# Neighbourhood attention in units of four rows by sixteen columns of queries

## The edit

The 32 units are cut otherwise: each is four grid rows by sixteen columns of queries (still 64 queries of four heads) against a block of 8 or 11 rows by 32 columns of keys, 256 keys in half of the units and 352 in the others. Scores, `soft`, exponent, `divide`, turns and products run over these widths; a unit has 4 or 6 turned blocks in place of 8, and 8 or 12 products in place of 16.

For that, the scaled queries are written to a buffer of their own in the new order, the values are first copied into four windows of 32 columns (by VectorE for the first tile, by GpSimd for the second), and there are tables for three kinds of column group, with and without a row mask. The row masks, and the column masks of the second tile, are added by GpSimd. Each bias load is cut from 4 transfers into 16; two of the loads' flips by TensorE are 3 matmuls of 384 columns in place of 4 of 480.

```diff
+Q_ROWS, Q_COLS, KEY_COLS = 4, 16, 32
+KEY_ROW0, KEY_ROWS, TABLE_ROW0 = (0, 0, 4, 8), (8, 11, 11, 8), (4, 0, 0, 0)
+KEY_COL0, COL_KIND, KIND_AT = (0, 8, 24, 32), (0, 1, 1, 2), (16, 8, 0)
...
     def load_bias(self, sp, i):
         for p in range(2):
             for hh in range(2):
-                view = bass.AP(tensor=self.rpb.tensor, offset=i * (4 * head) + (2 * p + hh) * head,
-                               ap=[[1, COLS_W], [RPB_W, REL_R], [1, COLS_W]])
...
+                for rr in range(Q_ROWS):
+                    at = (4 * i + 2 * p + hh) * head + rr * RPB_W + RPB_PAD - Q_COLS
+                    view = bass.AP(tensor=self.rpb.tensor, offset=at, ap=[[1, Q_COLS], [RPB_W, TABLE_ROWS], [1, RAW_COLS]])
...
     def turn_bias(self, pe, i):
-        for n in range(4):
-            last = self.nc.tensor.matmul(self.core.bank(4 + n, 480), self.flip, self.bias[i][:, n * 480:(n + 1) * 480],
+        for n in range(3):
+            last = self.nc.tensor.matmul(self.core.bank(4 + n, 384), self.flip, self.raw[i][:, n * 384:(n + 1) * 384],
...
+    def gather_v(self, engine, i, j):
+        v = self.tile(QKV2["v"] + i)[:, :, KEY_COL0[j]:KEY_COL0[j] + KEY_COLS]
+        part = self.windows[i][:, j * ROWS * KEY_COLS:(j + 1) * ROWS * KEY_COLS].rearrange("p (r c) -> p r c", c=KEY_COLS)
+        engine.tensor_copy(part, v).then_inc(self.gathered, 1)
...
+    def mask_rows(self, pool, i):
+        lines = KINDS * 2 * TABLE_ROWS
+        self.nc.gpsimd.tensor_tensor(self.inner[i].rearrange("p (r c) -> p r c", c=KEY_COLS),
+                                     self.edge[i].rearrange("p (r c) -> p r c", c=KEY_COLS),
+                                     self.rows.unsqueeze(2).to_broadcast([P, lines, KEY_COLS]), ALU.add).then_inc(self.row_masked, 1)
+    def gpsimd(self, pool, pw, last):
+        pw.wait_product(pool, 1)
+        pool.wait_ge(self.bias_ready, 1)
+        self.mask_rows(pool, 0)
+        last[0].wait_product(pool, last[1])
+        pool.wait_ge(self.taken, self.all_taken)
+        pool.wait_ge(self.gathered, COL_GROUPS)
+        for j in range(COL_GROUPS):
+            self.gather_v(self.nc.gpsimd, 1, j)
+        pool.wait_ge(self.bias_ready, 2)
+        raw = self.raw[1].rearrange("p (r c) -> p r c", c=RAW_COLS)
+        for kind, at in enumerate(KIND_AT):
+            self.nc.gpsimd.tensor_tensor(self.kind_of(self.edge[1], kind), raw[:, :, at:at + KEY_COLS],
+                                         self.col_mask(kind, P, 2 * TABLE_ROWS, KEY_COLS), ALU.add).then_inc(self.col_masked, 1)
+        pool.wait_ge(self.col_masked, KINDS)
+        self.mask_rows(pool, 1)
...
         def score(n):
-            k = self.z[:, (QKV2["k"] + i) * T:(QKV2["k"] + i + 1) * T]
+            i, r, j = self.unit(n)
+            keys = self.tile(QKV2["k"] + i)[:, KEY_ROW0[r]:KEY_ROW0[r] + KEY_ROWS[r], KEY_COL0[j]:KEY_COL0[j] + KEY_COLS]
+            queries = self.queries[i][:, (COL_GROUPS * j + r) * COLS_W:(COL_GROUPS * j + r + 1) * COLS_W]
...
+                out = core.ps[to, g // 2 * BANK:g // 2 * BANK + self.keys(n)]
+                last = nc.tensor.matmul(out, queries[rows], keys[rows], start=True, stop=True)
...
         def soft(n):
+            if j == 0 and r == 1:
+                dve.wait_ge(self.row_masked, i + 1)
+            elif i and j == 0 and r == 0:
+                dve.wait_ge(self.col_masked, KINDS)
+            table, keys = (self.inner if r in (1, 2) else self.edge)[i], self.keys(n)
...
         self.na.take_bias(dve, own, 1)
+        dve.wait_ge(self.na.q_ready, 2)
+        for j in range(COL_GROUPS):
+            self.na.gather_v(vector, 0, j)
         evict(23)
```

More of the change, by code:

```diff
@@ L1687 @@
 RPB_W = REL_C + 2 * RPB_PAD
+Q_ROWS, Q_COLS, KEY_COLS = 4, 16, 32
+ROW_GROUPS, COL_GROUPS = ROWS // Q_ROWS, COLS_W // Q_COLS
+TABLE_ROWS, RAW_COLS = 12, 48
+KEY_ROW0, KEY_ROWS, TABLE_ROW0 = (0, 0, 4, 8), (8, 11, 11, 8), (4, 0, 0, 0)
+KEY_COL0, COL_KIND, KIND_AT = (0, 8, 24, 32), (0, 1, 1, 2), (16, 8, 0)
+TABLE = TABLE_ROWS * KEY_COLS
+KINDS = len(KIND_AT)
 CONV = 31
@@ L1700, in second_gains, with __init__ @@
         column(name, by_tile(a[name][0]), 2)
-def row_start(r):
-    return min(max(r - NA_KR // 2, 0), ROWS - NA_KR)
 class Neighbourhood:
-    SIGNALS = ("flip_loaded", "raw_loaded", "flipped", "bias_ready", "q_ready", "nv_turned", "nv_ready",
+    SIGNALS = ("flip_loaded", "raw_loaded", "flipped", "bias_ready", "col_masked", "row_masked", "q_ready", "gathered", "nv_turned", "nv_ready",
                "scores_ready", "max_ready", "exp_ready", "p_ready", "p_turned", "pT_ready", "pv_done",
                "out_gated", "na_dve_own")
-    def __init__(self, core, sb, c_in, rpb, z, mix, raw, flip):
+    def __init__(self, core, sb, c_in, rpb, z, mix, queries, pad, consts):
@@ L1714, in __init__ @@
         self.core, self.nc, self.c_in, self.rpb, self.z, self.mix = core, core.nc, c_in, rpb, z, mix
         scratch = core.at("na_scratch", [P, 9 * T], B_HI)
[L1716 to L1719, removed]
+        n = self.n_table = KINDS * 2 * TABLE
@@ new lines, in __init__ @@
+        late = core.at("na_tables", [P, 2 * n], B_HI + 9 * T * 4)
+        self.n_raw = 2 * TABLE_ROWS * RAW_COLS
+        self.raw = [pad[:, 0:self.n_raw], core.work[:, n:n + self.n_raw]]
+        self.edge = [pad[:, 0:n], late[:, 0:n]]
+        self.inner = [core.work[:, 0:n], late[:, n:2 * n]]
+        self.flip, self.cols, self.rows = consts[:, 0:P], consts[:, P:P + KINDS * KEY_COLS], \
+            consts[:, P + KINDS * KEY_COLS:P + KINDS * KEY_COLS + KINDS * 2 * TABLE_ROWS]
+        self.v = [scratch[:, 2 * i * T:2 * (i + 1) * T] for i in range(2)]
@@ L1720, in __init__, with signals @@
         self.probs, self.pT = scratch[:, 4 * T:7 * T], scratch[:, 7 * T:9 * T]
+        self.windows = [z[:, 0:2 * T], core.at("na_windows", [P, 2 * T], B_HI + 9 * T * 4 + 2 * n * 4)]
+        self.queries = queries
         self.col = sb("na_col", [P, 2 * 8])
[L1723 to L1726, removed]
+    def signals(self, sems, taken, all_taken, gated):
+        self.taken, self.all_taken, self.gated = taken, all_taken, gated
+        (self.flip_loaded, self.raw_loaded, self.flipped, self.bias_ready, self.col_masked, self.row_masked, self.q_ready,
+         self.gathered, self.nv_turned, self.nv_ready, self.scores_ready, self.max_ready, self.exp_ready, self.p_ready,
@@ L1727, in signals, with unit, keys, tile @@
          self.p_turned, self.pT_ready, self.pv_done, self.out_gated, self.dve_own) = sems
+    @staticmethod
+    def unit(n):
+        i, rest = divmod(n, ROW_GROUPS * COL_GROUPS)
+        return (i, *divmod(rest, COL_GROUPS))
+    @staticmethod
+    def keys(n):
+        return KEY_ROWS[Neighbourhood.unit(n)[1]] * KEY_COLS
+    def tile(self, n):
+        return self.z[:, n * T:(n + 1) * T].rearrange("p (r c) -> p r c", c=COLS_W)
     def load_constants(self, sp):
-        sp.dma_start(self.flip, self.c_in["flip"]).then_inc(self.flip_loaded, 16)
@@ L1731, in load_constants @@
-        sp.dma_start(self.edge, self.c_in["edge"]).then_inc(self.flip_loaded, 16)
+        for dst, name in ((self.flip, "flip"), (self.cols, "na_cols"), (self.rows, "na_rows")):
+            sp.dma_start(dst, self.c_in[name]).then_inc(self.flip_loaded, 16)
     def load_bias(self, sp, i):
@@ L1737, in load_bias @@
             for hh in range(2):
-                view = bass.AP(tensor=self.rpb.tensor, offset=i * (4 * head) + (2 * p + hh) * head,
-                               ap=[[1, COLS_W], [RPB_W, REL_R], [1, COLS_W]])
-                dst = self.bias[i][hh * COLS_W:(hh + 1) * COLS_W, p * self.n_bias:(p + 1) * self.n_bias]
-                sp.dma_start(dst.rearrange("p (r c) -> p r c", c=COLS_W), view).then_inc(self.raw_loaded, 16)
+                for rr in range(Q_ROWS):
+                    at = (4 * i + 2 * p + hh) * head + rr * RPB_W + RPB_PAD - Q_COLS
+                    view = bass.AP(tensor=self.rpb.tensor, offset=at, ap=[[1, Q_COLS], [RPB_W, TABLE_ROWS], [1, RAW_COLS]])
+                    first = hh * COLS_W + rr * Q_COLS
+                    dst = self.raw[i][first:first + Q_COLS, p * self.n_raw // 2:(p + 1) * self.n_raw // 2]
+                    sp.dma_start(dst.rearrange("p (r c) -> p r c", c=RAW_COLS), view).then_inc(self.raw_loaded, 16)
@@ L1743, in turn_bias @@
     def turn_bias(self, pe, i):
-        pe.wait_ge(self.flip_loaded, 32)
-        pe.wait_ge(self.raw_loaded, 64 * i + 64)
-        for n in range(4):
-            last = self.nc.tensor.matmul(self.core.bank(4 + n, 480), self.flip, self.bias[i][:, n * 480:(n + 1) * 480],
+        pe.wait_ge(self.flip_loaded, 48)
+        pe.wait_ge(self.raw_loaded, 256 * i + 256)
+        for n in range(3):
+            last = self.nc.tensor.matmul(self.core.bank(4 + n, 384), self.flip, self.raw[i][:, n * 384:(n + 1) * 384],
@@ L1756, in turn_v, with take_v @@
+    def turn_v(self, pe, i, half):
+        pe.wait_ge(self.gathered, 4 * i + 2 * half + 2)
+        for t in range(TT):
+            at = (TT * half + t) * P
```

(127 more changed lines are left out.)

## The program it belongs to

```python
GRID_W, NA_HEADS, NA_HEAD_DIM, NA_ROWS, NA_COLS = 64, 8, 32, 8, 16
def neighborhood_attention(q, k, v, rpb):
    rows = S // GRID_W
    row_start = jnp.clip(r - kh // 2, 0, rows - kh)
    row_idx = row_start[:, None] + jnp.arange(kh)[None, :]
    col_start = jnp.clip(c - kw // 2, 0, GRID_W - kw)
    col_ok = (c[None, :] >= col_start[:, None]) & (c[None, :] < col_start[:, None] + kw)
    ...
    s = jnp.einsum('brqhd,brjkhd->bhrqjk', qg, kband) * (dh ** -0.5)
    bias = rpb[:, idx_r, idx_c]
    s = jnp.where(col_ok[None, None, None, :, None, :], s + bias[None], -jnp.inf)
    p = jax.nn.softmax(s.reshape(B, H, rows, GRID_W, kh * GRID_W), axis=-1)
    out = jnp.einsum('bhrqjk,brjkhd->brqhd', p, vband)
```

## Baseline

| | before |
|---|---|
| median of 3 runs (lowest, highest) | 3276.08 us (3274.20, 3278.11) |
| span of the profiled execution | 3276.3 us |
| busy PE, DVE, ACT, POOL over the span | 3194.9, 2128.7, 1243.1, 1578.4 us |
| the loop of attention units, from the first `soft` to the last matmul of values | 1558.1 to about 1649.6 us |
| granted TensorE clock in it | 1.00 of full speed |

### One profiled run, no edit

One profiled execution on the slowest core, in us unless ns is written; L12 is line 12 of the kernel. 1 busy time (PEld: TensorE's weight loads), 2 busy tenths in 40 slices (PEclk: granted clock), 3 DMA queues, 4 the chain that ended last, 5 costly groups with the idle time before them and its releaser, 6 DMA issues. The chain is left out here.

```text
span 3276.3 us, 43168 instructions
## 1 busy us (share of the span) xinstructions
PE 3194.9 (98%) x16024; PEld 2539.6 (78%) x16024; DVE 2128.7 (65%) x2677; ACT 1243.1 (38%) x2368; POOL 1578.4 (48%) x1676
## 2 busy tenths in 40 slices
PE   8999999999999999999999999999999999999998
PEld 6777887888888887877677688877768778788776
DVE  5444233866666668873855666759445988887888
ACT  4333123422222224323853645554345622322324
POOL 3222333566666653332044155644516267877884
PEclk9999999999999999999999999999999999999999
DMA  3010111111111111112012011134122211111114
GB/s 104 28 28 27 39 40 48 46 52 52 52 52 52 52 50 43 46 43 57 9 39 52 21 33 30 39 103 126 29 40 84 94 46 52 48 56 52 49 46 148
DMA packets 333891, 172.32 MB, mean 53 GB/s; under 512 B 78336, under 2 KB 325632, under 8 KB 333696
## 3 DMA queue, kind: packets, MB, share of 16 engines
q1 hardware_dynamic: 330352, 161.30, 17.4%
q10 hardware_dynamic: 3344, 8.39, 0.7%
HBM read 161.26 MB, written 8.39 MB: 52 GB/s over the span
## 5 line engine op out<-in xcount | busy, mean ns | idle before, releaser
L256 POOL TENSOR_TENSOR ff_lo<-ff_raw,ff_hi 128x256 fp32r<-128x256 f32 x242 | 228.5, 946 | 271.2 <-ACT ff_hi L235 261.9
L488 POOL TENSOR_TENSOR first_lo<-cf_raw,first_hi 128x256 fp32r<-128x256 f32 x242 | 240.0, 1005 | 116.0 <-ACT first_hi L481 114.9
L280 PE MATMUL psum_all<-h_hi,ff_hi 128*128 128x512 f32 x576 | 235.6, 409 | 9.6 <-DVE h_lo L731 3.7
L488 POOL TENSOR_TENSOR ff_lo<-ffp_raw,ff_hi 128x256 fp32r<-128x256 f32 x194 | 169.8, 881 | 142.9 <-ACT ff_hi L481 142.9
L280 PE MATMUL psum_all<-h_hi,ff_lo 128*128 128x512 f32 x576 | 226.5, 393 | 0.0
L280 PE MATMUL psum_all<-h_lo,ff_hi 128*128 128x512 f32 x576 | 226.1, 393 | 0.0
L247 POOL CAST ff_hi<-ff_raw 128x256 fp32r<-128x256 f32 x116 | 55.9, 482 | 320.5 <-PE psum_all L280 305.4
L481 ACT ACTIVATE first_hi<-cf_raw 128x256 fp32r<-128x256 f32 x242 | 100.1, 417 | 269.7 <-PE psum_all L527 253.2
L2680 DVE TENSOR_TENSOR x_resid<-x_resid,psum_all 128x1024 f32<-128x1024 f32 x112 | 136.8, 1221 | 93.4 <-PE psum_all L527 92.8
L256 POOL TENSOR_TENSOR out_lo<-out_raw,out_hi 128x256 fp32r<-128x256 f32 x120 | 117.4, 981 | 158.4 <-ACT out_hi L235 151.3
L527 PE MATMUL psum_all<-ff_hidden_hi,ff_hi 128*128 128x512 f32 x480 | 186.9, 389 | 3.8 <-DVEq L2687 2.7
(11 more groups left out here) (624 smaller groups left out, 9329.7 us busy)
## 6 DMA issues: line engine op xcount, KB each, us to landing
ff_raw<-w_in_dram SPq DMA_DIRECT2D x104, 256.0 KB, 2.9
cf_raw<-ffn_w_up_dram SPq DMA_DIRECT2D x82, 256.0 KB, 2.9
cf_raw<-ffn_w_down_dram SPq DMA_DIRECT2D x52, 256.0 KB, 2.7
ffp_raw<-w_up_dram SPq DMA_DIRECT2D x41, 256.0 KB, 2.7
ffp_raw<-w_down_dram SPq DMA_DIRECT2D x41, 256.0 KB, 2.7
out_raw<-w_out_dram SPq DMA_DIRECT2D x32, 256.0 KB, 2.7
out_raw<-w_in_dram SPq DMA_DIRECT2D x32, 256.0 KB, 2.9
out_raw<-ca_wo_dram SPq DMA_DIRECT2D x32, 256.0 KB, 2.7
```

The lines of the kernel that those rows point to most:

```text
L256: self.nc.gpsimd.tensor_tensor(self.lo[slot][:, :], self.raw[raw][:, at:at + 2 * P], self.hi[slot][:, :].bitcast(F32), ALU.subtract).then_ ...
L280: last = self.nc.tensor.matmul(out[:, n:n + step], wt[slot][:, w], x[:, a], start=(k == 0 and m == 0), stop=(k == self.kts - 1 and m == 2))
L488: self.nc.gpsimd.tensor_tensor(lo, self.source(u, c), hi.bitcast(F32), ALU.subtract).then_inc(self.split_done, 1)
```

## A guess before measuring

No engine alone but a ring of TensorE and VectorE, ScalarE close behind, was taken to bound the kernel; 26 us from 32 units, 2 from the loop's ends, less small costs, summed to about 26 us: 3250 us, 3243 to 3259 (8 in 10).

## Measured

The edit saved 0.59% of the run time.

The changed kernel takes 3254.84 us (median of 4 runs, 3253.02 to 3257.36) against 3275.14 us before (median of 4, the three known before and one more). The ratio is 0.9941, 95% interval 0.9927 to 0.9955: 15 to 24 us less.

The account below looks back on a forecast made before the run.

Parts of the forecast that it names:

- GpSimd's masks: Beside the loop's first units, on an engine idle before: they may slow VectorE by 1 or 2 us.
- ahead of the loop: Before the first units: shorter flips win 2 to 3 us in all; against it, the bias load lands some 2 us late.
- a ring of TensorE and VectorE: In the loop, `soft`, `divide`, turns, products, scores, next `soft`: 5.25 us for two units falls to 3.5; 1.8 us each said.
- bias and row maximum (`soft`) to `divide`: Ring step on VectorE, `soft` and its reciprocal: from 1.42 us to 1.0.
- `divide` to turns: Ring step, VectorE's `divide` until TensorE's turns start: from 1.07 us to 0.75.
- turns to products: Ring step on TensorE: turns go from 8 blocks to 5, from 1.02 us to 0.64.
- products to scores: Ring step on TensorE: products go from 16 to 10, from 0.58 us to 0.37.
- scores to the next `soft`: Ring step, TensorE's scores and a hop releasing the next `soft`: from 1.16 us to about 0.75.
- the ends: The loop's two ends, beside its 32 units: they give another 2 us.
- strongest way to a loss: GpSimd's chain several times slower beside VectorE, second tile late, loop stands still 30 us: 3282 us; slower at all 0.03.
- TensorE's two flips of bias tables: Ahead of the loop: a quarter fewer matmuls, a fifth fewer columns each, from 3.38 to about 2.0 us.
- The bias load in 16 transfers: Second bias load, ahead of the loop: 4 transfers become 16 at 0.4 us each, landing some 2 us after the flip's present start.

## Looking back

### Why the prediction was right, and where it fell short

Forecast were 3250 us, between 3243 and 3259; measured 3254.84. The direction and the main cause were right. The gain was 20 us where about 26 were forecast (the forecast's own terms add up to 26 to 28), and the shortfall is more than one term. Against the forecast, GpSimd's masks cost about 5 us more, and the loop without them gave about 4 less; ahead of the loop about 1 us more was won. Another 2 us of the profiled gain lie behind the loop, in unchanged code and within the spread between runs: they are luck.

**The main cause of the gain: fewer keys in a unit.** The forecast said that the loop's 32 units run in a ring of TensorE and VectorE, with ScalarE close behind, that every step of it shrinks as the mean width falls from 512 to 304 keys, and that 2.62 us a unit become about 1.8. Measured were, undisturbed, 2.03 us for units of 352 keys and 1.56 to 1.78 for units of 256. The steps came near their forecast sizes: as means over both widths, bias and row maximum (`soft`) to `divide` 0.98 us (1.0 forecast), `divide` to turns 0.74 (0.75), turns to products 0.70 (0.64), products to scores 0.42 (0.37), scores to the next `soft` 0.81 (0.75). That the width does it was shown on the old kernel: with its units cut from 512 to 256 keys and nothing else rebuilt, they took 1.56 to 1.75 us, and the loop fell from 91.3 to 60.4 us.

Whether the ring sets the period, as forecast, or TensorE alone was not separated by a run. In wide units TensorE's steps leave no gap: by starts they take 1.02, 1.02 and 0.58 us before, which is the whole 2.62, and 0.75, 0.81 and 0.47 in units of 352 keys, which is the whole 2.03, while the trace shows its turns released by VectorE's divide at the same time. That VectorE counts too is seen where the divides of the first units were written in a slower form: three units then followed each other by 2.28, 2.33 and 2.09 us, where the plain form without the late masks took 2.02, 2.22 and 1.92.

**The loop's sum.** Forecast were 26 us for the units and 2 for the ends. With the masks that GpSimd adds beside the first units (the second tile's) left out, the loop fell from 91.3 to 67.5 us, 23.8 of these 28. From the first unit's products to the last's, a unit took 60.0 us / 31 = 1.94 on average, against 81.4 / 31 = 2.63 before; the forecast of 1.8 holds for undisturbed units only. About 1 us of the difference lies where TensorE turns the second tile's values between units: products there follow by 3.05, 2.53, 3.05 and 2.53 us, 3.0 more than four units of 2.03, and the kernel before lost 2.0 in the same place. The rest was not traced to single steps.

**The step that was mis-sized: GpSimd's masks beside the first units.** They "may slow VectorE by 1 or 2 us", it was said. They cost 6.6 us: without them the loop took 67.5 us in place of 74.1. The kernel took 3248.38 us in place of 3254.84; against the kernel before, timed beside each, 24 to 35 us less in place of 15 to 24. Two pairs of divides took 3.40 and 3.61 us in place of 0.62, 5.8 us in excess, each pair ending just behind a mask; done twice, the masks held four pairs, and the loop took 80.0 us. A share on top is TensorE's clock: kept waiting, it was busy 1.48 us of six, the granted clock went from 1.00 to 0.50, and the first 352-key scores took 1.38 us to the next step, with 0.75 in the units at full clock. Hold and clock were not taken apart by a run. By the starts in the two traces, counted from the first `soft`, the turns behind the second held pair came 4.6 us later than without the masks, and the products of the unit two on, when the clock was back, 6.2 us later; so about 1.6 us were lost at the low clock, an estimate.

**How the hold works.** Of VectorE's instructions beside the masks only the plain divides were held; `soft`, which reads its scores from PSUM, ran at 0.41 us in the middle of a mask, and the same division written with a sum output beside it took 0.48 us under the masks, brought the loop to 68.6 us and kept the clock at 1.00 in the loop's first 25 us. The Trainium skill (SBUF — State Buffer, section Who interferes with whom) gives the reason: GpSimd's one port pair is VectorE's second pair, a tensor_scalar in its two-port mode needs it, the form that writes out its accumulator does not, and the one that comes first keeps the pair for its whole instruction. The trace agrees: each of the three long divides began while a mask ran and ends 0.14 or 0.15 us behind that mask, so that a divide passes once for each mask. None of them lost more than the length of the mask that ran when it began, 1.8 or 4.1 us. No view names the mode of a divide, but its lengths fit: from 256 to 512 keys the plain form grows by 0.14 us, the other by 0.10 from 256 to 352, about twice as much for each key.

**The other side.** The forecast's strongest way to a loss was that GpSimd would run several times slower beside VectorE and that the second tile's tables would come late. The reverse happened: GpSimd's chain of copies and masks, taken at 20 us, ended 12 us after the last drain, at 1567.4 us and long before the second tile's units, and VectorE paid.

**Ahead of the loop.** TensorE's two flips of bias tables were forecast at 2.0 us each and took 2.10 and 2.17, from 3.38. The bias load in 16 transfers was to land some 2 us late: TensorE waited 1.25 us for it. The narrower first scores, which the forecast did not name here, brought the first `soft` another 0.4 us nearer. Together 1.6 us were won there, with up to 1 forecast; the four kernels with the new code started the loop between 1554.65 and 1556.62 us and the two with the old at 1558.12 and 1558.38, so the size is known to a microsecond or two. VectorE's four copies of values took 1.50 us in idle time, as said.

### What to carry to other kernels

When work is moved to an idle GpSimd, ask which VectorE instructions run beside it and in what form, not how busy either is: here 9.5 us of masks held two pairs of divides for 5.8 us, and the clock of TensorE, which waited for them, fell. Place such work where VectorE has nothing on the critical path, or write the few instructions beside it in a form that is not held. And price a softmax ring by the width of its units first: the old layout at 256 keys was as fast a unit as the new.

### What the runs showed of the hardware that was not expected

Back-to-back instructions of GpSimd and of VectorE took turns, one for one, so that a pair of divides of 0.62 us lasted through two masks: 3.40 us, and 5.24 us where a row mask was followed by a column mask. TensorE's granted clock was 1.00 in the stretch from 1562 us, 0.87 in the next and 0.50 from 1566 to 1572; the engine had been busy 0.58, 0.74 and 0.17 of 2 us in the first three of these stretches. A hold of VectorE's divides so came back as matmul steps of nearly twice their length. A rest did not always do this: behind the loop of the same kernel TensorE was busy 0.62 and 0.96 of 2 us in two stretches on end, and its clock stayed at 1.00. A transfer of a sixteenth of the bias table costs SyncE's queue 0.47 us to issue, where one of a quarter cost 0.76, so cutting it finer made the load 4.5 us longer.
